# PSUM pairs waited for one at a time in the dense stages of a two-layer mixer and expert kernel, with two gate products ahead of a branch's low parts

### Which function is being tuned?

```python
p = modulate(rms_norm(x), ...) @ w_in                 # 1024 -> 7072 columns
br_attn = attention(p);  br_conv = gb * short_conv(gc * u, conv_w)
br_pool = pool_branch(p, ...)
z = gelu(p[SGU]); u, v = z[:512], rms_norm(z[512:])
br_sgu = u * (einsum('gpq,bnqgc->bnpgc', sgu_w, v) + sgu_b)
gates = sigmoid(p[GATE_OFF:].reshape(..., 4, 1024))
merged = sum over the 4 branches of gates * (branch @ w_branch)
x = x + m2 * (merged @ w_o)
x = x + m5 * grouped_moe(modulate(rms_norm(x), ...))   # top 2 of 16 experts
```

### Which lines change?

Seven edits, nothing of the computation is altered:

1. The wait at the end of `gated` for all sigmoids and products goes. Instead the first chunk that writes a pair waits for that pair's own last user (`pair_free`): pairs 0 and 1 for the last sigmoid out of them, pairs 2 and 3 for the last product.
2. SGU on PE: U0, U1, U2, mixing 0 and 1, U3, mixing 2 and 3. On ACT the weight split comes ahead of the gelu of each U chunk, and the fourth gelu comes behind the high parts of mixed tiles 0 and 1. On DVE the split of U2's weights comes behind the first of the normed values, and the last split between mixed tiles 1 and 2.
3. SGU: G1 ahead of P0.
4. Conv: G1 ahead of P0.
5. Pooling: G1 ahead of P0 (G0 already was).
6. WO: its first chunk waits for the low parts of `merged` one contraction step at a time (`by_part`) and not for all eight.
7. The small transpose ahead of WO moves behind WO's first chunk.

```diff
@@ -629,11 +629,13 @@
...
 
-            def chunk(l, s, x, pair, k0=0, kn=KD):
+            def chunk(l, s, x, pair, k0=0, kn=KD, by_part=False):
 
...
                 for k in range(kn):
+                    if by_part:
+                        pe.wait_ge(S("m_lo"), at("m_lo", l, k + 1))
                     for i, (a, b) in enumerate(((w[0], x[0]), (w[0], x[1]), (w[1], x[0]))):
...
@@ -788,8 +790,9 @@
...
 
-                    pe.wait_ge(S("g_sig"), at("g_sig", l, (q + 1) * KD))
-                    pe.wait_ge(S("g_prod"), at("g_prod", l, (q + 1) * KD))
+                def pair_free(q, pair):
...
+                    pe.wait_ge(S("g_sig" if pair < 2 else "g_prod"), at("g_sig" if pair < 2 else "g_prod", l, q * KD + KD - 1 + pair % 2))
 
...
@@ -904,33 +907,50 @@
...
                     for t in range(NT):
+                        if j == 0 and t % 2 == 0:
+                            pair_free(0, t // 2)
                         for i in range(2):
...
                 home = (3, 0, 1, 2)
-                for g in range(BC):
-                    pe.wait_ge(S("w_lo"), split_no(l, S_U + g))
-                    if g:
-                        pe.wait_ge(S("sv_sq"), at("sv_sq", l, min(2 * g, NT)))
-                    chunk(l, S_U + g, (hH, hL), home[g]).then_inc(S("prod"), 1)
-                pe.wait_ge(S("sgv"), at("sgv", l, NT))
-                for g in range(BC):
...
+                def sgu_mix(g):
...
+                for g in range(BC):
+                    pe.wait_ge(S("w_lo"), split_no(l, S_U + g))
+                    if g:
+                        pe.wait_ge(S("sv_sq"), at("sv_sq", l, min(2 * g, NT)))
+                    else:
+                        pair_free(0, home[g])
+                    chunk(l, S_U + g, (hH, hL), home[g]).then_inc(S("prod"), 1)
+                    if g == 2:
+                        pe.wait_ge(S("sgv"), at("sgv", l, NT))
+                        sgu_mix(0)
+                        sgu_mix(1)
+                sgu_mix(2)
+                sgu_mix(3)
                 pe.wait_ge(S("sgu_sum"), at("sgu_sum", l, 2))
-                gated(1, G_SG)
+                gate(1, G_SG, 0)
+                pe.wait_ge(S("sgu_sum"), at("sgu_sum", l, 3))
+                gate(1, G_SG, 1)
+                gated(1, G_SG, 2)
 
...
                         pe.wait_ge(S("w_lo"), split_no(l, S_CV + w))
-                        if w >= 4:
+                        if w < 4:
+                            pair_free(1, w)
+                        else:
                             pc, pj = divmod(w - 4, 3)
...
@@ -941,7 +961,10 @@
...
                 pe.wait_ge(S("cv_cu"), at("cv_cu", l, 3))
-                gated(2, G_CV)
+                gate(2, G_CV, 0)
+                pe.wait_ge(S("cv_evac"), at("cv_evac", l, 2 * BC - 1))
+                gate(2, G_CV, 1)
+                gated(2, G_CV, 2)
 
...
@@ -950,6 +973,8 @@
...
                             pe.wait_ge(S("po_pp"), at("po_pp", l, g - 1))
+                        else:
+                            pair_free(2, g)
                         chunk(l, S_PO + g, (hH, hL), g % 2).then_inc(S("prod"), 1)
...
@@ -960,22 +985,30 @@
...
                             pe.wait_ge(S("br_lo"), at("br_lo", l, 3 * BC + h - 1))
+                        else:
+                            pair_free(2, 2 + h)
                         last = mm(psb(2 + h % 2)[:, 0:SEQ], poolw[:, BC - 1 - h, :], pooled[h % 2][:, 0:SEQ], start=True, stop=True)
...
                         last.then_inc(S("po_mix"), 1)
-                gated(3, G_PO, 1)
...
-                pe.wait_ge(S("par_gc"), 32 * (l + 1))
-                pe.transpose(psb(3)[:, TOK:TOK + 2 * KD], grows, ident[0:2 * KD, 0:2 * KD]).then_inc(S("gc_tr"), 1)
-                pe.wait_ge(S("m_lo"), at("m_lo", l, KD))
+                pe.wait_ge(S("po_pp"), at("po_pp", l, BC))
+                gate(3, G_PO, 1)
+                gated(3, G_PO, 2)
...
                             pe.wait_ge(S("w_sc"), at("w_sc", l, n - 1))
-                        chunk(l, S_WO + n, (mH, mL), n % 2).then_inc(S("prod"), 1)
+                        else:
+                            pair_free(3, n)
+                        chunk(l, S_WO + n, (mH, mL), n % 2, by_part=n == 0).then_inc(S("prod"), 1)
+                    if n == 0:
+                        pair_free(3, 2)
+                        pair_free(3, 3)
+                        pe.wait_ge(S("par_gc"), 32 * (l + 1))
+                        pe.transpose(psb(3)[:, TOK:TOK + 2 * KD], grows, ident[0:2 * KD, 0:2 * KD]).then_inc(S("gc_tr"), 1)
                     if n >= 1:
...
@@ -1361,13 +1394,23 @@
...
                 act_f(srt[:, 0:NT], rst[:, 0:NT], ACT.Sqrt).then_inc(S("sum_rt"), 1)
-                for g in range(BC):
...
+                def gate_out(g):
                     act.wait_ge(S("prod"), done_no(l, S_U + g))
+                    split(S_U + g + 2)
                     act_f(uT[g][:, 0:W(l)], psb((3, 0, 1, 2)[g])[:, 0:W(l)], ACT.Gelu_apprx_tanh).then_inc(S("sgu_u"), 1)
-                    split(S_U + g + 2)
-                for g in range(BC):
...
+                def mixed_hi(g):
                     act.wait_ge(S("sgu_sum"), at("sgu_sum", l, g + 1))
...
+                for g in range(3):
+                    gate_out(g)
+                mixed_hi(0)
+                mixed_hi(1)
+                gate_out(3)
+                mixed_hi(2)
+                mixed_hi(3)
                 gated(1, G_SG)
...
@@ -1829,20 +1872,30 @@
...
                     stt(sgv[:, t, :], sgv[:, t, :], rst[:, t:t + 1], g_sgu, ALU.mult, ALU.mult).then_inc(S("sgv"), 1)
-                for g in range(BC):
-                    split(S_U + g + 2)
-                for g in range(BC + 1):
-                    if g < BC:
-                        dve.wait_ge(S("sgu_mix"), at("sgu_mix", l, g + 1))
-                        m3 = psb((3, 0, 1, 2)[g])[:, 0:W(l)].rearrange("p (t q) -> p t q", q=P)
-                        um = umix[g % 2][:, 0:W(l)]
-                        if g >= 2:
-                            dve.wait_ge(S("br_lo"), at("br_lo", l, BC + g - 1))
-                        link(tt(um.rearrange("p (t q) -> p t q", q=P), m3,
-                                sgub[:, None, g * P:(g + 1) * P].to_broadcast([P, NT, P]), ALU.add))
-                        tt(um, um, uT[g][:, 0:W(l)], ALU.mult).then_inc(S("sgu_sum"), 1)
-                    if g >= 1:
-                        branch_lo(1, g - 1, umix[(g - 1) % 2])
+                    if t == 0:
+                        split(S_U + 2)
+                split(S_U + 3)
+                split(S_U + 4)
...
+                def mixed(g):
+                    dve.wait_ge(S("sgu_mix"), at("sgu_mix", l, g + 1))
+                    m3 = psb((3, 0, 1, 2)[g])[:, 0:W(l)].rearrange("p (t q) -> p t q", q=P)
+                    um = umix[g % 2][:, 0:W(l)]
+                    if g >= 2:
+                        dve.wait_ge(S("br_lo"), at("br_lo", l, BC + g - 1))
+                    link(tt(um.rearrange("p (t q) -> p t q", q=P), m3,
+                            sgub[:, None, g * P:(g + 1) * P].to_broadcast([P, NT, P]), ALU.add))
+                    tt(um, um, uT[g][:, 0:W(l)], ALU.mult).then_inc(S("sgu_sum"), 1)
...
+                mixed(0)
+                mixed(1)
+                branch_lo(1, 0, umix[0])
+                branch_lo(1, 1, umix[1])
+                split(S_U + 5)
+                mixed(2)
+                mixed(3)
+                branch_lo(1, 2, umix[0])
+                branch_lo(1, 3, umix[1])
                 gated(1, G_SG)
...
```

### What did one profiled run look like?

One profiled execution on the slowest core, in us unless ns is written; L12 is line 12 of the kernel. 1 busy time (PEld: TensorE's weight loads), 2 busy tenths in 40 slices (PEclk: granted clock), 3 DMA queues, 4 the chain that ended last, 5 costly groups with the idle time before them and its releaser, 6 DMA issues.

```text
span 2388.3 us, 28736 instructions
## 1 busy us (share of the span) xinstructions
PE 2142.1 (90%) x10673; PEld 1734.2 (73%) x10673; DVE 1373.4 (58%) x1496; ACT 992.8 (42%) x1290; POOL 368.7 (15%) x400
## 2 busy tenths in 40 slices
PE   5879999899979999978999866999999989889994
PEld 3556787788768888867878654667788767778783
DVE  2646554755765433266888666453333454559885
ACT  3645412211211222225888655442422222338883
POOL 3300000000000001003555423000000000015552
PEclk7989999999989999998999987999999999999997
DMA  7020144444654232119999552003334343269994
GB/s 271 1 62 1 32 133 133 112 118 129 193 165 146 58 119 75 41 74 338 389 371 375 187 199 70 1 1 84 93 77 114 85 131 115 73 223 356 370 369 149
DMA packets 247398, 360.00 MB, mean 151 GB/s; under 512 B 22528, under 2 KB 180480, under 8 KB 245760
## 3 DMA queue, kind: packets, MB, share of 16 engines
q1 hardware_dynamic: 219776, 297.65, 38.2%
q0 software_dynamic: 22336, 42.07, 5.0%
q10 hardware_dynamic: 5184, 18.88, 2.0%
HBM read 354.23 MB, written 36.78 MB: 164 GB/s over the span
## 4 chain that ended last, share of the span: by engine, by line
PE 72%; DVE 11%; DMA 8%; ACT 5%; issue 3%; SPq 1%; POOL 0%; DVEq 0%; ACTq 0%; POOLq 0%
PE ps L639 33%; PE ps L629 17%; PE ps L641 8%; DMA RING<-in_moe_w 4%; PE ps L862 3%; DMA MGZ<-in_mod_w 2%; PE ps L1038 1%; PE ps L821 1%; PE ps L846 1%; PE ps L847 1%; DVE WS L1711 1%; PE ps L848 1%; ACT HTH L1484 1%; PE ps L810 1%; PE ps L1003 1%
## 5 line engine op out<-in xcount | busy, mean ns | idle before, releaser
L639 PE MATMUL ps<-HTH,WS 128*128 128x512 f32 x1664 | 587.4, 400 | 31.4 <-DVE WS L1711 13.2
L639 PEld LDWEIGHTS ps<-HTH,WS 128*128 128x128 f32 x1664 | 317.2, 191 | 109.6 <-issue 15.2
L639 PE MATMUL ps<-HTL,WS 128*128 128x512 f32 x832 | 330.2, 397 | 0.0
L629 PE MATMUL ps<-HTH,MGH 128*128 128x512 f32 x1000 | 283.4, 407 | 13.2 <-DVE MGH L2069 13.2
L1269 ACT ACTIVATE WS<-RAWB 128x1024 fp32r<-128x1024 f32 (+1 forms) x128 | 162.7, 1272 | 292.3 <-PE ps L641 97.0
L1711 DVE TENSOR_TENSOR WS<-RAWB,WS 128x1024 fp32r<-128x1024 f32 (+1 forms) x128 | 190.6, 1489 | 158.4 <-ACT WS L1269 158.3
L629 PE MATMUL ps<-HTL,MGH 128*128 128x512 f32 x800 | 232.4, 403 | 9.4 <-DVE HTL L2079 9.4
L641 PE MATMUL ps<-HTH,WS 128*128 128x256 f32 x832 | 235.7, 283 | 0.0
L629 PEld LDWEIGHTS ps<-HTH,MGH 128*128 128x128 f32 x1000 | 190.8, 195 | 55.8 <-DVE MGH L2069 8.9
L1484 ACT ACTIVATE HTH<-RING 128x2048 fp32r<-128x2048 f32 x100 | 191.2, 1912 | 82.3 <-DMA RING<-in_moe_w 59.3
L639 PE MATMUL ps<-BRH,WS 128*128 128x512 f32 x512 | 183.4, 397 | 16.9 <-DVE BRL L1857 13.3
(11 more groups left out here) (336 smaller groups left out, 3775.1 us busy)
## 6 DMA issues: line engine op xcount, KB each, us to landing
RING<-in_moe_w SPq DMA_DIRECT2D x300, 512.0 KB
RAWB<-in_w_in SPq DMA_DIRECT2D x112, 512.0 KB, 4.3
MGZ<-in_mod_w SPq DMA_DIRECT2D x80, 512.0 KB, 4.1
RAWB<-in_w_branch SPq DMA_DIRECT2D x64, 256.0 KB, 4.7
MGZ<-y_rows POOLq DMA_DIRECT2D x20, 512.0 KB, 6.8
RAWB<-in_w_o SPq DMA_DIRECT2D x16, 512.0 KB, 3.9
HTF<-in_mod_w SPq DMA_DIRECT2D x6, 1024.0 KB
h_rows<-BR ACTq DMA_DIRECT2D x10, 512.0 KB, 2.6
```

What stands on the lines that cost most here:

```text
L629: last = mm(out, a, b, start=(first and i == 0), stop=(stop and i == 2))
L639: last = mm(psb(pair)[:, 0:SEQ], a[:, k0 + k, :], b[:, k, 0:SEQ], start=go, stop=end)
```

### How fast was the old version?

| what | value |
|---|---|
| median of 3 runs | 2390.65 us (2380.67 to 2391.29) |
| span of the profiled execution | 2388.3 us |
| PE busy | 2142.1 us (90% of the span) |
| DVE busy | 1373.4 us (58%) |
| ACT busy | 992.8 us (42%) |
| chain that ended last, share by engine | PE 72%, DVE 11%, DMA 8%, ACT 5%, issue 3% |
| mean granted TensorE clock | 0.941 |

### What happened to the run time?

Change in run time: -2.3%.

The changed kernel has a median of 2331.53 us over 4 runs (2328.72 to 2335.57), the kernel before 2388.83 us (4 runs, 2380.67 to 2391.29). The medians differ by 57 us. The ratio is 0.977, 95% interval 0.976 to 0.979, which is 54 us less (50 to 58). Forecast were 59 less and 2331 us. A second set of runs of both, taken with the later experiments, gave 0.977 (0.975 to 0.980), or 55 us less (49 to 60).

What follows compares the result with a forecast made beforehand. TensorE was taken to bound the kernel, with only its idle and low-clock time to win. Layer one 39.6 us and layer two 19.7, in all 59.3 off the 2388.3 span, plus 2.35, gave 2331 us; own range 2323 to 2341, all cases 2319 to 2352.

Steps and rivals of the forecast that it cites:

- What bounds the kernel: Whole kernel: TensorE is busy for 90% of the span; only its idle time and low-clock time can be won.
- Edit 1: Ends of `gated`: waits for DVE's last product end, 8.9 us less in layer one and 3.9 in layer two, clock apart.
- third rival: Ends of `gated`: another wait ended at the same time, so 12.8 us and 7.2 of clock stay, 2351; chance 0.05.
- Edit 2: SGU: the wait for DVE's second mixed tile ends, mixing 3 waits for gelu; net 4.6 and 1.7 us less.
- the 1.8 us on U2's weights: SGU, layer two: an earlier split of U2's weights shrinks the 2.3 us wait on WS to about 0.5.
- Conv's G1: Conv: G1 covers the wait for the last low part; 7.0 us (6.1 to 8.4), clock included, and 2.1 in layer two.
- Third gates: G2's weights come late: 0.7 us in each of three branches, -2.1 in layer two; -0.2 in layer one's SGU.
- WO: Last projection: waits ahead of it end, 4.7 us in layer one and 3.7 in two; clock 2.1 and 2.5 more.
- Clock terms: Dense stages: low clock behind TensorE's longer waits ends, 12.6 us in layer one and 7.0 in layer two.
- The rival of short waits: Dense stages: nine new short waits each bring the low clock at about 2 us, 18 in all, 2349; chance 0.16.
- The rival of DVE's string in layer one: Conv, layer one: the 10.2 us wait for weights grows by the 18.7 us won ahead of it, 2350; chance 0.12.
- The rival of a lower clock in long dense stretches: Dense stages: fewer pauses bring less than full clock; slower by over 0.5% below 0.94, about 2412 at 0.93; chance 0.02.

Runs made afterwards that it cites:

- the experiment on ACT's order: Changed kernel with the fourth U chunk's gelu ahead of its weight split on ACT, and G1 back behind P0 in SGU alone; ratio 0.9778 to the kernel before.
- the filled kernel: Kernel before, all waits kept, with matmuls of 256 columns that nobody reads put into TensorE's waits; ratio 0.9952 to the kernel before.
- the experiment with another spread: Changed kernel with four conditioning steps per weight split up to SGU's end and three from conv on (three and four before); median 2322.35 us, 0.9727 to the kernel before.

### Why was the prediction right?

**What bounds the kernel.** Right. Removing TensorE's waits and its low clock gave what their rows said, and each edit alone gave its forecast within its interval of ±5 us.

**The number.** 2331.5 for 2331 is closer than the method is good for, and in part chance. The two traces differ by 54.5 us and the two ratios give 54 and 55, against 59.3: some 5 us less than was summed up. The terms that came out smaller are the clock terms as a mean and, in this trace, the pace of two stages, both below.

**Edit 1.** Right, 20.0 forecast and 19.8 (14 to 26) measured. The third rival, that the joint wait had not held TensorE, is out: the rows are gone and so is their time. One detail was misread and changes no number: pair 3 is not written two pairs of tiles into V, it is first written by U0, so the cover at V is longer than was said.

**Edit 2.** The mechanism and the new wait (1.5 and 1.2 for 1.4 and 1.2) were right, and so was the 1.8 us on U2's weights, where 0.4 us is left. Forecast 14.3, measured 11.7 (7 to 16).

**Conv's G1.** The wait left (3.5 for 2.9), the slack given back at the third gate (1.0 for 1.2) and a later short one, worked out as 1 to 2 us at the fifth, came (0.9 and 0.5 at the fifth and sixth). The step left one thing out: a wait of 1.1 us for weights ahead of conv's G0. And where 7.0 was to include the clock, P0 still runs behind a low stretch (0.70 over 9.0 us). Conv with its seam gave 12.8 for 13.5.

**Third gates.** Right in layer two, 2.4 for 2.1. That SGU had nothing to win from G1 holds for the change as made too (0.2 us with edit 2 alone). It no longer does once mixing 3 stops waiting, as the experiment on ACT's order shows (2.4 us).

**WO.** 6.4 for 6.8 and 5.9 for 6.2.

**Clock terms.** The mechanism is shown by the filled kernel: 18.4 of 19.6 us at the seams of its trace. The size was too high for a mean: by the timing 8 to 15 us. It was read from the execution with the lowest mean clock of the 38 for which it is on record.

**The rival of short waits** that hold the clock down did not come. The new waits of 0.4 to 1.5 us stand in stretches at 1.00 (windows above from 444.11 and 1660.96). What the Trainium skill, "TensorE: Matmul & The Clock Gate", section "A second HAM failure mode: psum-queue depth-cycling", tells of frequent small idle times is not seen here for such waits.

**The rival of DVE's string in layer one** did not come. The row on weights went from 10.2 to 11.8 us, not by 18.7, and the two waits of before, ahead of conv's chunks, are in it with 8.3 us (9.0 in the second execution). The other 3.5 stand at conv's gates, where edit 4 put most of them. The string is not fixed in time, it goes with TensorE; but it does cost those 12 us and the clock behind them, and the experiment with another spread shows that the spread of the conditioning steps sets most of them.

**The rival of a lower clock in long dense stretches** did not come: from 694 to 992 us of the changed kernel's trace the granted clock was 1.00 throughout.

**Layer one gave 35.4 us and not 39.6.** Of the 4.2 missing, 1.9 is the pace of the attention stage (next section), as the two executions of the changed kernel show, and some 1.7 the same in pooling: there one gate with its product took 12.48 us before (860.23 to 872.71) and 12.72 after (844.84 to 857.56), seven times.

### What carries over to other kernels?

Where a joint wait at the end of a loop covers several buffers, look at which buffer the next work writes, and wait for that one; here that gave 19.8 us, the most of the four parts as measured. Price a wait of the bounding engine by its length and by the clock behind it, and give the second as a range, from more than one execution. A cover judged worthless because nothing waits at its place is worth judging again once the last wait ahead of it is removed.

### What did the runs show of the hardware?

**Which waits lower the clock.** I went through TensorE's waits over 0.4 us in the dense stages of all eleven traces, apart from those with another wait within 6 us. None of 87 waits under 1.75 us was followed by the low level. Of 30 between 1.75 and 2.6 us, 19 were; of 16 between 2.6 and 3.2, 14; of 31 above, all. In between the length does not settle it. The same wait of 2.04 us ahead of pooling's P0, in the kernel before and in the one with edits 6 and 7 alone, was followed by the low level once and once not:

```profile
854.24:863.00 8.76, 8.76 (x41) 7.66 (x42) 2.70 (x3) 2.30 (x2) 0.00 (x0) 0.81 0.82 322
```

```profile
854.57:863.00 8.43, 8.43 (x47) 7.35 (x48) 3.58 (x3) 2.30 (x2) 0.00 (x0) 1.00 0.92 340
```

A low stretch cost 1.7 us here (8.76 x 0.19), and 2.9 behind the longer waits (9.81 x 0.30). Counted so, taking a wait from 2 to 1.5 us can be worth more than the half us.

**Two paces at full clock.** The same instructions of the changed kernel, attention's eight gates and products of layer one with no wait in them, in two executions, from G0's first matmul to V's:

```profile
268.73 0.58 PE L641 MATMUL ps<-HTH,WS 128*128 128x512 f32 x1
...
371.75 0.50 PE L629 MATMUL ps<-WS,HTH 128*128 128x512 f32 x1
```

```profile
266.86 0.58 PE L641 MATMUL ps<-HTH,WS 128*128 128x512 f32 x1
...
367.98 0.50 PE L629 MATMUL ps<-WS,HTH 128*128 128x512 f32 x1
```

103.02 and 101.12 us, both at granted clock 1.00: a chunk of 48 matmuls takes 8.48 us in one and 8.32 in the other. Before and with edit 1 alone the attention stage ran at the faster one, with edit 2, 3 to 5, or 6 and 7 alone, whose code there is that of before, at the slower. So it is not set by the code of the stage. Nor does a change of pace need a wait: in the trace of the kernel with another spread of conditioning steps the attention stage goes from 8.32 us (the gate chunk from 329.47) to 8.48 (the one from 355.86) without any idle time of TensorE between, across the small sums of conditioning rows at 342 us. What sets it was not found. It is up to 2% of a stage, and makes differences under 2 us between stages of two single traces unsafe to read.
